# Hybrid decoder step on one core: two semaphore waits of GpSimd left out in the light slots of the differential stage

## The chip, the cores and the metric

One core of a Trainium2 chip runs the whole kernel. The metric is the device time of one execution in microseconds (us), the median of several runs; lower is better. Engines are named TensorE (PE in the profile), VectorE (DVE), ScalarE (ACT), GpSimd (POOL) and SyncE (SP). SyncE issues DMAs only.

## The reference, cut to what matters

One layer of a decoder, for a prompt of 2048 positions (one sequence, 1024 wide) and for 8 samples of one position each with 4096 cached positions. `h = RMSNorm(x)`, `z = h @ w_in`; half of the columns feed retention (4 heads), half feed differential attention (4 heads):

```
def diff_attend(q, q_pos, k, k_pos, v, lam):
    s = einsum('bqhcd,bkhcd->bhcqk', q, k) * DH_DIFF ** -0.5
    p = softmax(where(k_pos <= q_pos, s, NEG_INF))
    a = p[:, :, 0] - lam * p[:, :, 1]
    return einsum('bhqk,bkhe->bqhe', a, v)
```

Queries and keys are normalised and partly rotated first, each head's output is normalised and gated, and an output projection closes the layer. The samples attend over paged caches (`cache_k`, `cache_v`), 32 pages of 128 positions per sample; the change touches where the products of a sample's query with its cached keys are made.

## The kernel before, in words

Four stages run one after the other: set-up (norms, the samples' own projection), retention, differential attention, output projection. The retention stage has the key products of five more sample rows on GpSimd (L589 too) beside VectorE's low parts of `h` (L970 there), with no such waits in front.

**The differential stage** is a software pipeline over 64 blocks: 4 heads of 16 query blocks of 128 rows. Every engine has its own program, a loop over slots `s` = 0 to 69, and the engines meet only through counting semaphores. In slot `s` the stage projects block `s` (`products`, L1628 to L1630, 24 matmuls in fp32 split in high and low parts), scores block `a = s - 4` (its two maps, `score`, L1693 to L1696), and turns and weighs the probabilities of block `c = s - 5` (`turn_a` L1666, `weigh` L1677). Block `c` of a head has `c % 16 + 1` key blocks of 128. With at most eight its scores fit one unit of 1024 columns; with more there are two units. A slot is *light* here if block `s - 5` has one unit or does not exist, and *heavy* if it has two. Slots 0 to 12, 21 to 28, 37 to 44 and 53 to 60 are light.

**VectorE**, in a light slot, in this order: low part of the second half of `h` (`split_h(2s+1)`, L1513); gate of the last output (L1576); softmax coefficients (L1563, L1564); combination of the two maps (`combine`, L1569); low parts of query and key of block `s - 3` (`split_qk`, L1531 and L1533); low part of the first half of the next `h` (`split_h(2s+2)`, L1513); bias of the first map (L1543); the sums over the previous slot's key products (`row_keys_dve`, L596), which free their places in the ring; steps of a sample row; gate and squares of the new projection (`gate_z`, L1521 and L1525, which raises `ssq_ready`); bias of the second map (L1543).

**ScalarE** makes the high parts (L1278, L1316, L1317), the exponentials (L1357), and the copies out of PSUM; in a light slot its queue has the first exponential, then the copy of the turned probabilities (`keep_a`, L1338), then the copies of the projection (`keep_z`).

**GpSimd**, in slot `s`:

- even `s`: norm and rotary of the two blocks `s - 2` and `s - 1` (`norm_and_rope`, L1431 to the rotary, L488 to L493; it waits for `ssq_ready` of block `s - 1` and raises `roped`, for which ScalarE's `split_qk` of the next slot waits);
- odd `s`: scaling of two gates (`scale_gates`, L1461);
- every fourth slot: the closing norm of four blocks (`finish`, L1468 to L1479, with one DMA);
- in slots with cached keys: two waits, then the key products of the slot (`row_keys_pool`, L589): one multiplication of 128 x 1024 fp32 for two pages, in place in a ring of three, after the load of that place has landed.

Three samples' rows have their keys here: 16 products each, in slots 0 to 9, 23 to 34 (none in 31) and 48 to 58, two in some slots (a *pair*, one row "x2" in the timeline) and one in others. The counts are written out by hand (`DIFF_PLAN`, L755): slots 0 to 9 have 2, 2, 1, 2, 1, 2, 1, 2, 1, 2; slots 48 to 58 have 1, 2, 1, 2, 1, 2, 1, 2, 1, 2, 1. SyncE issues the row loads in the order of the plan, each as soon as its place in the ring is free (`row_load`, L579).

The two waits in front of the products say: not before VectorE has made the low parts of query and key in this slot (`qk_low`, raised by L1533), and not before it has made `split_h(2s+2)` (`half_low`, raised by L1513).

```
                if s in R.keys:
                    if is_block(s - SLAG + 1):
                        pool.wait_ge(qk_low, s - SLAG + 2)
                    pool.wait_ge(half_low, 2 * s + 3)
                row_keys_pool(pool, R, s)
```

Of the kernel before, what the change touches and what calls it, by code (L numbers as in the profile page):

```python
# [33 lines left out]
NT = SEQ // P  # L34
# [548 lines left out]
def row_keys_pool(pool, R, s):  # L583
    for r, j in R.keys.get(s, []):
        if j == 0:
            pool.wait_ge(R.q_loaded, 16 * r + 16)
        R.wait_loaded(pool, ("k", r, j))
        slot = R.slot(("k", r, j))
        pool.tensor_tensor(slot[:], slot[:], bc(R.q_row[:].unsqueeze(1), [P, 2, 512]), ALU.mult  # L589
                           ).then_inc(R.keys_times_q, 1)  # L590
# [87 lines left out]
def row_store(pool, io, R, s):  # L678
    for r in range(R.count):
        if s == R.own[r] + 1:  # L680
            row = R.first + r
            pool.wait_ge(R.row_dve, ROW_DVE * (r + 1))
            pool.dma_start(io["row_stats"][row:row + 1].rearrange("b s k -> (b s) k"), R.row_stat[r % 2][:]
                           ).then_inc(R.row_stored, 16)
            pool.dma_start(io["row_outs"][row:row + 1].rearrange("b m x -> (b m) x"), R.row_out
                           ).then_inc(R.row_stored, 16)
# [6 lines left out]
def units_of(i):  # L693
    w = (i + 1) * P
    return [w] if w <= 1024 else [1024, w - 1024]
# [3 lines left out]
SLAG = 4  # L699
OLAG = SLAG + 1  # L700
# [24 lines left out]
def is_block(a):  # L725
    return 0 <= a < TILES
# [405 lines left out]
def diff_stage(nc, io, g):  # L1132
    R = DIFF_ROWS
    with ExitStack() as ctx:
# [57 lines left out]
        qk_low = sem("qk_low")  # L1192
# [18 lines left out]
        def out_weights_at(s):  # L1211
            x = s - TILES
            return range(0) if not 0 <= x < 5 else range(4) if x == 0 else range(3 * x + 1, 3 * x + 4)
# [211 lines left out]
        def _(pool):  # L1425
            chain = Chain(pool, pool_chain)

            def norm_and_rope(b):
                pool.wait_ge(ssq_ready, 2 * b + 2)
                x_ = ssq[b % 2]  # L1430
                chain.link(pool.tensor_tensor(x_[:], x_[:], bc(g.pool_c[:, C_EPS:C_EPS + 1], [P, HC]), ALU.add))  # L1431
                rsqrt_in_loop(pool, chain, g, rq[:], x_[:], nw_t[:], nw_h[:])
                x = zqk[b % ZRING][:].rearrange("p t (s d) -> p (t s) d", d=DH)
                chain.link(pool.tensor_tensor(x, x, bc(rq[:].unsqueeze(2), [P, HC, DH]), ALU.mult))
                x4 = zqk[b % ZRING][:].rearrange("p t (s d) -> p t s d", d=DH)
                for i, last in ((0, chain.step), (1, chain.link)):
                    part = x4[:, :, 2 * i:2 * i + 2, :]
                    last(pool.tensor_tensor(part, part, bc(g.gqk[:, i:i + 1, :].unsqueeze(1), [P, 2, 2, DH]), ALU.mult))
                t = 2 * b % NT
                cos = bc(g.rope_diff[:, 0, t:t + 2, :].unsqueeze(2), [P, 2, 4, HALF_ROT])  # L1440
                sin = bc(g.rope_diff[:, 1, t:t + 2, :].unsqueeze(2), [P, 2, 4, HALF_ROT])
                rotate_small(pool, chain, x4, cos, sin, ra[:].rearrange("p (t s) d -> p t s d", t=2),
                             rb[:].rearrange("p (t s) d -> p t s d", t=2))
                pool.sem_inc(roped, 1)

            def split_w(k, c):
                n = (k - 1) * DC + c
                pool.wait_ge(w_high, n + 1)
                pool.tensor_tensor(g.w_lo[:, c, :], w_raw[n % WRAW][:], g.w_hi[:, c, :], ALU.subtract
                                   ).then_inc(w_split, 1)  # L1450

            def split_out_weights(x):
                n = W_CHUNKS + x
                pool.wait_ge(w_high, n + 1)
                pool.tensor_tensor(out_part(g.wo_lo, x), w_raw[n % WRAW][:], out_part(g.wo_hi, x), ALU.subtract
                                   ).then_inc(w_split, 1)

            def scale_gates(b):
                pool.wait_ge(z_gated, 2 * b + 2)
                at = 2 * b % GRING  # L1460
                pool.tensor_tensor(gate[:, at:at + 2, :], gate[:, at:at + 2, :],  # L1461
                                   bc(g.gout_diff[:].unsqueeze(1), [P, 2, P]), ALU.mult).then_inc(gate_scaled, 1)

            def finish(grp):
                pool.wait_ge(o_gated, GROUP * (grp + 1))
                x, y, ms, rs1 = fin_x[:], fin_y[:], o_ms[grp % 3][:], rsum[grp % 3][:, :, 0]
                eps = bc(g.pool_c[:, C_EPS:C_EPS + 1], [P, GROUP])
                chain.link(pool.tensor_tensor(x, ms, rs1, ALU.mult))  # L1468
                chain.link(pool.tensor_tensor(x, x, rs1, ALU.mult))
                chain.link(pool.tensor_tensor(x, x, eps, ALU.add))  # L1470
                rsqrt_in_loop(pool, chain, g, y, x, fin_t[:], fin_h[:])
                chain.link(pool.tensor_tensor(y, y, rs1, ALU.mult))
                at = GROUP * grp % GRING
                u = gate[:, at:at + GROUP, :]
                pool.tensor_tensor(u, u, bc(y.unsqueeze(2), [P, GROUP, P]), ALU.mult).then_inc(u_ready, 1)
                pool.wait_ge(u_ready, grp + 1)
                head, t = head_of(GROUP * grp) + NH, GROUP * grp % NT
                dst = io["u_all"].rearrange("(t p) (h e) -> p t h e", p=P, e=P)
                pool.dma_start(dst[:, t:t + GROUP, head:head + 1, :].rearrange("p t o e -> p t (o e)"), u  # L1479
                               ).then_inc(u_stored[grp % len(u_stored)], 16)  # L1480

            for s in range(SLOTS + 2):
                k, t = s // NT, s % NT
                if s % 2 == 0 and 0 <= (s - 2) // 2 < TILES // 2:
                    norm_and_rope((s - 2) // 2)
                if s % 2 == 1 and 0 <= (s - 3) // 2 < TILES // 2:
                    scale_gates((s - 3) // 2)
                done = s - OLAG - 3
                if is_block(done) and done % GROUP == GROUP - 1:
                    finish(done // GROUP)  # L1490
                if s in R.keys:
                    if is_block(s - SLAG + 1):
                        pool.wait_ge(qk_low, s - SLAG + 2)
                    pool.wait_ge(half_low, 2 * s + 3)
                row_keys_pool(pool, R, s)
                if k + 1 < NH and t == NT - 1:
                    for x in range(DC):
                        split_w(k + 1, x)
                for x in out_weights_at(s):
                    split_out_weights(x)  # L1500
                row_store(pool, io, R, s)
# [666 lines left out]
```

## Time and profile before

| | us |
|---|---|
| median of 3 runs | 1842.45 |
| lowest and highest run | 1838.42, 1847.27 |
| the profiled execution, its own time | 1850.61 |
| its span, first to last instruction | 1848.8 |
| TensorE busy in the span | 1625.2 (88%) |
| VectorE busy | 1141.9 (62%) |
| GpSimd busy | 1047.4 (57%) |
| ScalarE busy | 728.4 (39%) |
| mean granted TensorE clock | 0.945 |

The differential stage runs from about 702 us of the span on. Its slots can be counted by VectorE's L1521, of which there are 64 in it, one in each of the slots 0 to 63. In a row of the timeline stand the start, the duration, engine, line, operation, the tile written and those read, their shapes, and how many like instructions the row merges; a bracket gives the idle time of the engine before it and what ended that. An instruction that has started and stands still for another engine's access shows a long duration, not idle time.

### The profile page before, as it was taken

Reading aid. Unit: us, or ns where it says so; the run is one execution under the profiler, and the core shown is the slowest. Engines: PE = TensorE matmul, PEld = TensorE weight load, DVE = VectorE, ACT = ScalarE, POOL = GpSimd, SP = SyncE. Lnnn points to the kernel's source line nnn. Section 1 sums busy time; section 2 is a strip of 40 time slices with the busy share of each in tenths; the row PEclk is TensorE's granted clock in tenths of the full one; section 3 lists DMA queues with packets and bytes.
Section 4 is the critical chain, followed back from the end, with each engine's and each line's share of the span. In section 5 each row is a group of like instructions: output and inputs, shape, how many; then the busy total and the mean of one; then the engine's idle time right before and its main releaser. Section 6 shows DMA issues by size and latency. Waiting matters only on the chain. (4 is left out here: it accounts for less than half of the span.)

```text
span 1848.8 us, 28500 instructions
## 1 busy us (share of the span) xinstructions
PE 1625.2 (88%) x8308; PEld 1203.9 (65%) x8308; DVE 1141.9 (62%) x1947; ACT 728.4 (39%) x1947; POOL 1047.4 (57%) x1927
## 2 busy tenths in 40 slices
PE   6868889898878985899998899999997887499999
PEld 1247657566666754677776777777776765366886
DVE  2469676666675644776657888566877665234511
ACT  2333233232232322456665576556664564210010
POOL 4658676767676635885638787664888564200000
PEclk9989999899999997899999999999998998699999
DMA  8664566656747532231223221143123115153441
GB/s 298 243 195 147 160 221 193 212 151 211 221 134 244 188 119 91 92 103 43 68 90 122 86 75 52 47 132 104 44 79 101 57 52 161 37 173 135 136 137 58
DMA packets 169629, 241.00 MB, mean 130 GB/s; under 512 B 15394, under 2 KB 82091, under 8 KB 169459
## 3 DMA queue, kind: packets, MB, share of 16 engines
q1 hardware_dynamic: 137970, 205.55, 35.1%
q10 hardware_dynamic: 28432, 25.21, 4.3%
q0 software_dynamic: 3072, 8.43, 1.2%
q8 instruction: 68, 1.11, 0.3%
q14 instruction: 87, 0.70, 0.1%
HBM read 211.37 MB, written 27.76 MB: 129 GB/s over the span
## 5 line engine op out<-in xcount | busy, mean ns | idle before, releaser
L589 POOL TENSOR_TENSOR s_ring<-s_ring,s_q_row 128x1024 f32<-128x1024 f32 x128 | 310.9, 2443 | 74.6 <-DMA s_ring<-in_cache_k 34.5
L1628 PE MATMUL s_z<-g_w_hi,s_h_hi 128*128 128x512 f32 x512 | 223.6, 437 | 26.3 <-DVE s_h_lo L1513 15.1
L1071 PE MATMUL s_z<-g_w_hi,s_h_hi 128*128 128x512 f32 x512 | 228.0, 445 | 17.9 <-DVE s_h_lo L970 15.8
L1677 PE MATMUL s_o<-s_v,s_aT 128*128 128x128 f32 x1088 | 169.7, 299 | 47.7 <-ACT s_aT L1338 47.6
L1073 PE MATMUL s_z<-g_w_hi,s_h_lo 128*128 128x512 f32 x512 | 206.8, 404 | 0.0
L1072 PE MATMUL s_z<-g_w_lo,s_h_hi 128*128 128x512 f32 x512 | 205.4, 401 | 0.0
L1357 ACT ACTIVATE s_p<-s_sc,s_neg_max 128x1024 f32<-128x1024 f32 (+4 forms) x192 | 166.9, 873 | 97.4 <-DVE s_neg_max L1543 66.1
L1630 PE MATMUL s_z<-g_w_hi,s_h_lo 128*128 128x512 f32 x512 | 204.0, 398 | 0.0
L1629 PE MATMUL s_z<-g_w_lo,s_h_hi 128*128 128x512 f32 x512 | 203.3, 397 | 0.0
L1677 PEld LDWEIGHTS s_o<-s_v,s_aT 128*128 128x128 f32 x1088 | 145.4, 203 | 88.0 <-ACT s_aT L1338 85.6
L970 DVE TENSOR_TENSOR s_h_lo<-g_hT,s_h_hi 128x512 fp32r<-128x512 f32 x128 | 159.8, 1288 | 6.6 <-ACT s_h_hi L861 4.0
L1543 DVE TENSOR_REDUCE s_unit_min<-s_sc 128x1 f32<-128x1024 f32 (+7 forms) x128 | 122.3, 983 | 49.2 <-PE s_sc L1694 40.4
L596 DVE TENSOR_REDUCE s_scores<-s_ring 128x16 f32<-128x1024 f32 x128 | 150.9, 1208 | 0.7
L1071 PEld LDWEIGHTS s_z<-g_w_hi,s_h_hi 128*128 128x128 f32 x512 | 99.7, 195 | 61.6 <-issue 30.6
L1628 PEld LDWEIGHTS s_z<-g_w_hi,s_h_hi 128*128 128x128 f32 x512 | 98.9, 193 | 61.5 <-DVE s_h_lo L1513 16.1
L1338 ACT COPY s_aT<-s_turn 128x512 f32<-128x512 f32 (+3 forms) x160 | 83.2, 520 | 137.2 <-PE s_turn L1666 137.0
L1513 DVE TENSOR_TENSOR s_h_lo<-g_hT,s_h_hi 128x512 fp32r<-128x512 f32 x128 | 117.8, 921 | 22.9 <-ACT s_h_hi L1278 20.0
L1693 PE MATMUL s_sc<-s_kT,s_qT 128*128 128x512 f32 (+3 forms) x320 | 128.3, 401 | 2.0 <-ACT s_p L1357 2.0
L1569 DVE SCALAR_TENSOR_TENSOR s_p<-s_p,s_coef,s_p 128x1024 f32<-128x1024 f32 (+4 forms) x96 | 121.4, 1265 | 2.4
L1694 PE MATMUL s_sc<-s_kT,s_qT 128*128 128x512 f32 (+3 forms) x320 | 117.6, 378 | 0.0
L929 POOL TENSOR_TENSOR s_qk<-s_qk,s_turned_part 128x128 f32<-128x128 f32 x64 | 32.8, 513 | 145.6 <-DVE s_turned_part L990 145.2
L1073 PEld LDWEIGHTS s_z<-g_w_hi,s_h_lo 128*128 128x128 f32 x512 | 99.1, 193 | 23.5
(241 smaller groups left out, 3519.5 us busy)
## 6 DMA issues: line engine op xcount, KB each, us to landing
s_ring<-in_cache_k SPq DMA_DIRECT2D x256, 256.0 KB, 3.1
s_ring<-in_cache_v SPq DMA_DIRECT2D x256, 256.0 KB, 3.0
w_raw<-in_w_in SPq DMA_DIRECT2D x8, 2048.0 KB, 9.4
x_in<-in_x_prompt SPq DMA_DIRECT2D x16, 512.0 KB, 6.9
s_table<-c_rope_ret ACTq DMA_DIRECT2D x64, 128.0 KB, 3.2
s_w_raw<-in_w_in ACTq DMA_DIRECT2D x32, 256.0 KB, 3.9
u_scratch<-s_gate POOLq DMA_DIRECT2D x32, 256.0 KB, 2.6
s_u_in<-u_scratch SPq DMA_DIRECT2D x16, 512.0 KB, 5.0
```

What stands on the lines that cost most here:

```text
L589: pool.tensor_tensor(slot[:], slot[:], bc(R.q_row[:].unsqueeze(1), [P, 2, 512]), ALU.mult).then_inc(R.keys_times_q, 1)
L596: dve.tensor_reduce(R.scores[r % 2][:, 2 * j:2 * j + 2, :], R.slot(("k", r, j))[:].rearrange("p i (s f) -> p i s f", f=DH), AX, ALU.add).t ...
L970: dve.tensor_tensor(h_lo[n % 3][:], half_of_h(g, n % HALVES), h_hi[n % 3][:], ALU.subtract).then_inc(half_low, 1)
L1071: pe.matmul(b[:], hi[:, c, :], g.w_hi[:, wc, :], start=(wc == 0), stop=False)
L1072: pe.matmul(b[:], hi[:, c, :], g.w_lo[:, wc, :], start=False, stop=False)
L1073: last = pe.matmul(b[:], lo[:, c, :], g.w_hi[:, wc, :], start=False, stop=(wc == DC - 1))
L1357: act.activation(dst, score_bank[e % 2][:, 0:w], ACT.Exp, bias=neg_max[a % 2][:, m:m + 1], scale=-1.0, accum_out=sums[a % 2][:, m, u:u + 1 ...
L1628: pe.matmul(z_bank[:], hi[:, c, :], g.w_hi[:, wc, :], start=(wc == 0), stop=False)
L1629: pe.matmul(z_bank[:], hi[:, c, :], g.w_lo[:, wc, :], start=False, stop=False)
L1630: last = pe.matmul(z_bank[:], lo[:, c, :], g.w_hi[:, wc, :], start=False, stop=(wc == DC - 1))
L1677: last = pe.matmul(o_bank[:, 0:P], aT[:, x * P:(x + 1) * P], v[:, (c - i + kb) % VRING, :], start=(kb == 0), stop=(kb == i))
L1693: pe.matmul(b[:, at:at + w], qT[a % 2][:, m, :], keys, start=True, stop=False)
```

## The change: what it does

In light slots GpSimd no longer waits for `qk_low` and `half_low` before the key products; they run as soon as GpSimd reaches them and their loads have landed. In heavy slots both waits stay as they are. Key products lie in 22 light slots (0 to 9, 23 to 28, 53 to 58) and in ten heavy ones (29 to 34 without 31, and 48 to 52).

```diff
-                if s in R.keys:
-                    if is_block(s - SLAG + 1):
-                        pool.wait_ge(qk_low, s - SLAG + 2)
+                heavy = is_block(s - OLAG) and len(units_of((s - OLAG) % NT)) > 1
+                if heavy and s in R.keys:
+                    pool.wait_ge(qk_low, s - SLAG + 2)
                     pool.wait_ge(half_low, 2 * s + 3)
                 row_keys_pool(pool, R, s)
```

## Rows read from the trace of the kernel before

**Rows 1.** Stretches: us, then busy time (instructions) of PE, PEld, DVE, ACT, POOL, PEclk, DMA, GB/s.
```profile
702.00:812.00 110.00, 89.15 (x418) 70.86 (x418) 76.73 (x115) 46.61 (x142) 84.63 (x138) 0.91 0.33 104
1164.00:1248.00 84.00, 80.08 (x461) 61.82 (x462) 47.69 (x98) 47.67 (x141) 52.29 (x140) 1.00 0.31 96
```
**Rows 2.** TensorE's timeline in slot 5.
```profile
758.88 0.49 PE L1677 MATMUL s_o<-s_v,s_aT 128*128 128x128 f32 x2 [3.92 <-ACT s_aT L1338]
```
**Rows 3.** GpSimd's waits from 700 to 1500 us: us in total, times, longest.
```profile
POOL s_ring L589 <- DVE s_k_parts L1533: 18.1, 10, 5.5
POOL s_ring L589 <- DVE s_h_lo L1513: 15.3, 2, 12.8
...
POOL s_ring L589 <- POOL s_zqk L493: 4.0, 15, 0.3
```
**Rows 4.** GpSimd's timeline, key products of slots 1 (second), 3, 5, 7 and 9.
```profile
722.08 2.40 POOL L589 TENSOR_TENSOR s_ring<-s_ring,s_q_row 128x1024 f32<-128x1024 f32 x1 [2.26 <-DMA s_ring<-in_cache_k]
...
738.56 5.15 POOL L589 TENSOR_TENSOR s_ring<-s_ring,s_q_row 128x1024 f32<-128x1024 f32 x2 [0.88 <-DVE s_k_parts L1533]
...
757.87 4.71 POOL L589 TENSOR_TENSOR s_ring<-s_ring,s_q_row 128x1024 f32<-128x1024 f32 x2 [0.88 <-DVE s_k_parts L1533]
...
777.56 4.69 POOL L589 TENSOR_TENSOR s_ring<-s_ring,s_q_row 128x1024 f32<-128x1024 f32 x2 [0.88 <-DVE s_k_parts L1533]
...
797.50 4.71 POOL L589 TENSOR_TENSOR s_ring<-s_ring,s_q_row 128x1024 f32<-128x1024 f32 x2 [1.22 <-DVE s_k_parts L1533]
```
**Rows 5.** VectorE's timeline, low parts of slots 3 and 5, squares of slots 3, 5 and 7.
```profile
737.75 0.68 DVE L1513 TENSOR_TENSOR s_h_lo<-g_hT,s_h_hi 128x512 fp32r<-128x512 f32 x1
...
739.68 0.41 DVE L1525 TENSOR_REDUCE s_ssq<-s_z_sq 128x4 f32<-128x256 f32 x1
...
757.05 0.68 DVE L1513 TENSOR_TENSOR s_h_lo<-g_hT,s_h_hi 128x512 fp32r<-128x512 f32 x1
...
759.95 0.41 DVE L1525 TENSOR_REDUCE s_ssq<-s_z_sq 128x4 f32<-128x256 f32 x1
...
780.34 0.41 DVE L1525 TENSOR_REDUCE s_ssq<-s_z_sq 128x4 f32<-128x256 f32 x1
```
**Rows 6.** Timelines of GpSimd and VectorE at three pairs: 160, 361 and 987 us.
```profile
160.53 5.21 POOL L589 TENSOR_TENSOR s_ring<-s_ring,s_q_row 128x1024 f32<-128x1024 f32 x2
161.60 4.68 DVE L970 TENSOR_TENSOR s_h_lo<-g_hT,s_h_hi 128x512 fp32r<-128x512 f32 x2
...
361.06 4.71 POOL L589 TENSOR_TENSOR s_ring<-s_ring,s_q_row 128x1024 f32<-128x1024 f32 x2
361.14 6.31 DVE L970 TENSOR_TENSOR s_h_lo<-g_hT,s_h_hi 128x512 fp32r<-128x512 f32 x2
...
987.33 4.75 POOL L589 TENSOR_TENSOR s_ring<-s_ring,s_q_row 128x1024 f32<-128x1024 f32 x2
988.18 4.45 DVE L1569 SCALAR_TENSOR_TENSOR s_p<-s_p,s_coef,s_p 128x512 f32<-128x512 f32 x1
```
**Rows 7.** Timelines of GpSimd and VectorE in slot 55.
```profile
1392.65 0.91 POOL L1461 TENSOR_TENSOR s_gate<-s_gate,g_gout_diff 128x256 f32<-128x256 f32 x1
1393.52 0.25 POOL L1468 TENSOR_TENSOR s_fin_x<-s_o_ms,s_rsum 128x4 f32<-128x4 f32 x1
...
1393.63 0.68 DVE L1513 TENSOR_TENSOR s_h_lo<-g_hT,s_h_hi 128x512 fp32r<-128x512 f32 x1
```
**Rows 8.** Timelines of VectorE and GpSimd in slots 53 and 57.
```profile
1372.20 0.35 DVE L1569 SCALAR_TENSOR_TENSOR s_p<-s_p,s_coef,s_p 128x128 f32<-128x128 f32 x1
...
1373.96 0.69 DVE L1513 TENSOR_TENSOR s_h_lo<-g_hT,s_h_hi 128x512 fp32r<-128x512 f32 x1 [0.87 <-ACT s_h_hi L1278]
...
1374.79 4.75 POOL L589 TENSOR_TENSOR s_ring<-s_ring,s_q_row 128x1024 f32<-128x1024 f32 x2 [2.62 <-issue]
...
1377.87 0.41 DVE L1525 TENSOR_REDUCE s_ssq<-s_z_sq 128x4 f32<-128x256 f32 x1
...
1421.01 4.66 POOL L589 TENSOR_TENSOR s_ring<-s_ring,s_q_row 128x1024 f32<-128x1024 f32 x2 [0.88 <-DVE s_k_parts L1533]
```

## The prediction

> **What bounds the kernel now.** The profiled execution took 1850.61 us, 8.2 us above the median of the runs, 1842.45 us. The change touches only differential slots with at most eight key blocks ("light" slots), so the first view to read is the stretch table: slots 0 to 10, with key products, against the light slots of head 2, which have none. In the first TensorE is busy 89.15 of 110 us, GpSimd 84.63 and VectorE 76.73; in the second TensorE is busy 80.08 of 84 [rows 1]. So where key products run, light slots are not bound by TensorE's own work: it waits. TensorE's timeline shows for what. In slot 5 it waits 3.92 us for ScalarE's copy of the turned probabilities [rows 2], which stands in ScalarE's queue behind the first exponential, and that needs VectorE's bias reduction, queued behind VectorE's L1531, L1533 and L1513. Light slots thus hang on a ring: GpSimd's norm and rotary, ScalarE's and VectorE's split, the bias, the gate's squares (L1525), and back to GpSimd.
>
> The third view is GpSimd's waits. Before L589 it waits 18.1 us in 10 pieces for L1533 and 15.3 us in two for L1513 [rows 3]. Most light slots never wait: GpSimd comes late out of its own chain and the semaphores are already high. The light waits that last are 0.88, 0.88, 0.88 and 1.22 us in slots 3, 5, 7 and 9 [rows 4], 2.62 in slot 53 (put down to "issue") and 0.88 in slot 57 [rows 8], and the two for L1513, which are slots 0 and 1. The rest of the 18.1 us (13.4) lies in heavy slots and stays.
>
> **The change part by part.** Removed: two semaphore waits in front of L589 in 22 slots. Nothing is computed differently and no DMA moves: the ring is freed by VectorE's L596 one slot later, as before, the row loads keep their order on SP's queue, and GpSimd's own order stays, with the next slot's norm or gate scaling behind the products. What moves is the start of the product pairs, by the idle times just named. The point is what they then start on top of.
>
> *How a pair meets VectorE.* A pair (two L589) takes about 4.7 us. The same VectorE operation, 512 wide with two SBUF inputs, lasts 0.68 us alone in slot 3 [rows 5] and two of them 6.31 us beside a pair [rows 6]: it stands still while a product runs. Whether VectorE gets in between the two products depends on when it asks. Asked 0.08 us after the pair's start (361.14 against 361.06) or 0.85 us after (988.18 against 987.33), it waits through both, ending 5.3 us after the pair's start in the second case, and the pair keeps its 4.71 and 4.75 us; asked 1.07 us after (161.60 against 160.53), it gets in between, and the pair takes 5.21 us [rows 6]. I found five pairs asked before 0.85 us, all waited through, and fifteen asked between 1.07 and 2.26 us, all let in.
>
> The Trainium skill's page "SBUF — State Buffer", section "Who interferes with whom", names the cause: a VectorE instruction with two SBUF inputs contends with a GpSimd instruction that reads SBUF, and the first holds the port for the whole instruction. By the letter of that rule VectorE would get in after one product; the rows show that it does not when it asks early. That reading is a rival below.
>
> *Slots 3, 5, 7, 9, 57.* Without the wait the pair starts where GpSimd's idle began: 738.56 - 0.88 = 737.68 us in slot 3, 756.99 in slot 5 [rows 4]. VectorE asks for L1513 at 737.75 and 757.05 [rows 5], 0.06 to 0.07 us later. Who goes first? In slot 55 another GpSimd operation (L1468) follows L1461 without a wait: it starts 0.04 us before L1461 ends and 0.11 us before VectorE's L1513, and takes 0.25 us: it went first [rows 7]. So I take it that the pair goes first and L1513, asking within 0.1 us, waits through both. In slot 3 it then ends at 737.68 + 5.3 = 743.0 instead of 737.75 + 0.68 = 738.4: 4.5 us later. Bounds: nothing (VectorE first), and 4.5. Let in after one product it would lose 2.2: 2.35 for the product (half of 4.7), 0.55 for itself, less the 0.68.
>
> *What carries over.* L1525 of the slot is behind L1513, and GpSimd's next norm waits for L1525. Before, the pair ended at 743.71, 762.58 and 782.25 [rows 4] and L1525 at 740.09, 760.36 and 780.75 [rows 5]: slacks of 3.6, 2.2 and 1.5 us. Delay in a slot = delay carried in + 4.5; carried on = that less the slack. Slot 3: 4.5, carries 0.9. Slot 5: 5.4, carries 3.2. Slot 7: 7.7, carries 6.2. Slot 9: 10.7, and there the key products of the head end, TensorE waits on the bias in that slot, and nothing behind is waiting for a fixed time: **10.7 us** go through to the end. What hides part of it in slots 3 and 5 is TensorE's own wait for GpSimd's chain; in slot 9 that cover is gone.
>
> *Slot 53.* Its pair would start at 1374.79 - 2.62 = 1372.17, 0.03 us before VectorE's combination L1569 at 1372.20 [rows 8], which then waits through the pair, to about 1377.1 or 1377.2. From L1569's start to L1513's end VectorE took 2.45 us, 0.87 of them idle; the idle goes, 1.2 us of work are left behind L1569, and L1513 ends at about 1378.35 instead of 1374.65: 3.7 us. The pair ended at 1379.54 before and L1525 at 1378.28 [rows 8], a slack of 1.3, so 2.4 us reach the next even slot. Slot 57 adds its 4.5: **6.9 us**.
>
> *Slots 0 and 1.* Their first three products would start when their loads land. The fourth still waits 2.26 us for its load [rows 4], whose ring place L596 frees in slot 1, behind VectorE operations that wait for TensorE: GpSimd's first norm does not move. L1513 of slot 0 may meet the first products. Nothing, since the next thing on the ring, the first norm, is held by that load; bound 4.5, the price of one meeting.
>
> *Single products and head 1.* Fifteen of the single products stand directly behind GpSimd's own rotary, 4.0 us of idle in all [rows 3], and no pair of slots 23 to 28 shows a wait: nothing. TensorE's granted clock is 0.91 where it waits and 1.00 where it does not [rows 1]; longer waits can add matmuls at the lower level (1.2 GHz): I take nothing, bound 3 us.
>
> **Sum:** 10.7 + 6.9 = 17.6 us on 1850.6, 1868.2 us for the profiled execution; scaled to the median (1842.45 / 1850.61), **1860 us**.
>
> **The rivals.** *VectorE let in after one product:* at each pair L1513 loses 2.2 us, not 4.5. Slots 3 and 5 then carry nothing on, since 2.2 is within their slacks; slot 7 carries 0.7, slot 9 comes to 2.9, slot 53 still carries 2.4, slot 57 adds 2.2: 7.5 us, 1850 us. For it: the fifteen pairs where VectorE was let in. Against: none of those was asked before 1.07 us. Chance 0.14. This is where the Trainium skill's rule, a lock for one instruction, would lead.
>
> *The collision does not happen:* VectorE keeps its turn from L1533 to L1513, the pair starts some 0.1 us earlier than now, as if the wait were still there. Only slot 53 shifts, and 2.4 us reach the end: 1845 us. The margin of 0.06 to 0.1 us is small enough for this; against it stands slot 55 [rows 7]. Chance 0.10.
>
> *Not slower: GpSimd is the bound.* In slots 3 to 9 GpSimd is busy nearly without a break, 19 to 20 us from pair to pair [rows 4]; if each idle time removed came straight off the ring, 3 x 0.88 + 1.22 + 2.62 + 0.88 = 7.4 us would go, 1835 us, and somewhat more with slots 0 and 1. It decides if VectorE's L1513 is through before the pair starts or costs less than 0.9 us in a slot. Against: the idle time removed is a fifth of the price of one meeting. Chance 0.07.
>
> **How the numbers follow.** About 0.5% (9.2 us, so 1833 to 1852) is what a measurement of this kernel can tell from no change. The forecast has 0.66, nearly all of it above 1852; a larger loss, where L1569 is caught too in slots 5, 7 and 9 (up to 0.7 each), slots 0 and 1 cost 4.5, slot 53 passes all of its 3.7 on and the clock costs 3, goes to 1870 and over: 0.03 beyond the range. Slower: 0.63 of the forecast, 0.06 of the first rival, 0.03 beyond, 0.72. Same: 0.03 + 0.08 + 0.10 + 0.03 of the last rival, 0.24. Faster: 0.04. The range, 1845 to 1870, leaves out the last rival, half of the second and the 0.03.
>
> **What would show it.** In the changed profile L1513 in slots 3, 5, 7, 9 and 57 lasts some 5 us instead of 0.68, L1569 of slot 53 about 4.8 instead of 0.35; pairs stay near 4.75 us (5.2 would mean that VectorE was let in). GpSimd's waits before L589 for L1533 fall to five, about 13.3 us. TensorE's wait for ScalarE's copy in slots 5, 7 and 9 grows from 3.92 us (slot 5) to 5 and more, and the stretch from slot 3 to slot 10 is some 11 us longer; slots 13 to 52 keep their lengths. Short L1513 in those slots would make the forecast wrong, and so would unchanged slot lengths behind long ones.

## The result and the profile after

| | before | after |
|---|---|---|
| median of 4 runs, us | 1841.29 | 1864.94 |
| lowest and highest, us | 1838.42, 1847.27 | 1861.38, 1865.17 |
| ratio, 95% interval | | 1.0120, 1.0091 to 1.0148 |
| profiled execution: own time, span, us | 1850.61, 1848.8 | 1864.77, 1863.0 |
| differential stage, us | 800.7 | 823.1 |

The change costs 23.7 us by the medians. The stage is counted here from TensorE's first L1628 (703.31 us before, 699.38 after) to the end of VectorE's last L1521 (1503.97 and 1522.45); it grew by 22.4 us. The profiled executions differ by only 14.2 us, because that of before lost some 8 us outside this stage, most of its distance from its median (9.3). So the stage is what has to be explained, and slots are measured by the ends of L1521. Every engine's instructions run in the same order as before.

Three stretches hold the loss. The view by stretches, TensorE alone: us, length, busy (matmuls), granted clock, DMA share, GB/s. Before, slots 3 to 10, 25 to 28, 53 to 58:

```profile
727.50:811.60 84.10, 69.03 (x344) 0.92 0.31 99
997.70:1048.10 50.40, 41.44 (x227) 0.97 0.31 99
1366.70:1438.20 71.50, 58.79 (x303) 0.90 0.29 90
```

The same slots after:

```profile
723.90:821.10 97.20, 74.35 (x344) 0.84 0.28 86
1008.60:1063.60 55.00, 41.66 (x227) 0.91 0.30 91
1380.80:1456.70 75.90, 60.55 (x302) 0.89 0.28 85
```

They are 13.1, 4.6 and 4.4 us longer, 22.1 together. In slots 3 to 10 the same 344 matmuls took 5.3 us more, at a granted clock of 0.84 in place of 0.92; the other 7.8 us are idle time of TensorE. All other slots are as before, but for slots 0 (+0.4), 16 (+1.4) and 45 (-1.6); slots 16 and 45 jump by as much between kernels below that treat them alike, with the granted clock (slot 16: 1.00 before, 0.90 after). The two stretches of [rows 1] after, all engines in the order given there:

```profile
702.00:812.00 110.00, 83.98 (x370) 66.42 (x370) 76.76 (x99) 40.64 (x125) 80.13 (x131) 0.84 0.31 97
1164.00:1248.00 84.00, 81.05 (x475) 63.42 (x474) 50.13 (x109) 49.49 (x142) 53.65 (x140) 1.00 0.27 82
```

VectorE is as busy in the first as before (76.76 against 76.73 us) with 99 instructions in place of 115: part of its busy time is standing still.

GpSimd's and VectorE's timelines of after in slots 3, 5, 7, 9 and 53, and at the pair of slot 55, show where; they answer to [rows 4, 5, 8]:

```profile
734.02 5.16 POOL L589 TENSOR_TENSOR s_ring<-s_ring,s_q_row 128x1024 f32<-128x1024 f32 x2
734.13 2.84 DVE L1513 TENSOR_TENSOR s_h_lo<-g_hT,s_h_hi 128x512 fp32r<-128x512 f32 x1
...
752.44 4.91 POOL L589 TENSOR_TENSOR s_ring<-s_ring,s_q_row 128x1024 f32<-128x1024 f32 x2
752.68 2.47 DVE L1533 TENSOR_TENSOR s_k_parts<-s_zqk,s_k_parts 128x128 fp32r<-128x128 f32 x1
755.07 2.82 DVE L1513 TENSOR_TENSOR s_h_lo<-g_hT,s_h_hi 128x512 fp32r<-128x512 f32 x1
...
773.92 5.03 POOL L589 TENSOR_TENSOR s_ring<-s_ring,s_q_row 128x1024 f32<-128x1024 f32 x2
773.98 2.73 DVE L1569 SCALAR_TENSOR_TENSOR s_p<-s_p,s_coef,s_p 128x384 f32<-128x384 f32 x1
776.63 2.60 DVE L1531 TENSOR_TENSOR s_q_parts<-s_zqk,s_q_parts 128x256 fp32r<-128x256 f32 x1
...
797.24 2.40 POOL L589 TENSOR_TENSOR s_ring<-s_ring,s_q_row 128x1024 f32<-128x1024 f32 x1
797.98 2.33 DVE L1569 SCALAR_TENSOR_TENSOR s_p<-s_p,s_coef,s_p 128x640 f32<-128x640 f32 x1
799.83 2.74 POOL L589 TENSOR_TENSOR s_ring<-s_ring,s_q_row 128x1024 f32<-128x1024 f32 x1 [0.19 <-DMA s_ring<-in_cache_k]
800.24 2.61 DVE L1531 TENSOR_TENSOR s_q_parts<-s_zqk,s_q_parts 128x256 fp32r<-128x256 f32 x1
...
1386.17 4.80 POOL L589 TENSOR_TENSOR s_ring<-s_ring,s_q_row 128x1024 f32<-128x1024 f32 x2
1386.25 2.47 DVE L1569 SCALAR_TENSOR_TENSOR s_p<-s_p,s_coef,s_p 128x128 f32<-128x128 f32 x1
1388.64 2.61 DVE L1531 TENSOR_TENSOR s_q_parts<-s_zqk,s_q_parts 128x256 fp32r<-128x256 f32 x1
...
1416.03 4.70 POOL L589 TENSOR_TENSOR s_ring<-s_ring,s_q_row 128x1024 f32<-128x1024 f32 x2
1416.06 5.23 DVE L1569 SCALAR_TENSOR_TENSOR s_p<-s_p,s_coef,s_p 128x512 f32<-128x512 f32 x1
```

An operation that has to stand still behind a product is called caught here. In slots 3, 5, 7, 9 and 53 the first product catches a VectorE operation, VectorE is let in between the two products, does that one operation, and in all but slot 3 its next one with two SBUF inputs is caught by the second product. (In slot 9 the second product first waits 0.19 us for its page, so this slot can't tell whether VectorE would have been let in without that.) In slot 53, L1569 is 2.47 us instead of 0.35 and L1531 2.61 instead of 0.42 (the same slot before): 2.1 and 2.2 us. Slot 57 looks like slot 5 (L1533 2.46, L1513 2.82). From then on VectorE is too late for GpSimd. The pair of slot 55 is another case: VectorE's L1569 asks 0.03 us after its start and stands still through both products. It did so before too (4.53 us, asking 0.77 us after the start), and so did the L1569 behind the pair of slot 23 (4.45 us in both kernels; [rows 6] has that of before).

Catches as such are not new, then. In slot 3 the second product of the pair at 738.56 [rows 4] caught one before the change as well:

```profile
741.39 2.60 DVE L1531 TENSOR_TENSOR s_q_parts<-s_zqk,s_q_parts 128x256 fp32r<-128x256 f32 x1
```

What the two-input operations of VectorE took beyond the shortest of the same shape, where that is over 0.4 us, adds up to 12.9 us in slots 3 to 10 before and to 23.1 us after. GpSimd's waits from 700 to 1500 us (us in total, times, longest), first after:

```profile
POOL s_ssq L1431 <- DVE s_ssq L1525: 146.2, 18, 17.5
POOL s_ring L589 <- DMA s_ring<-in_cache_k: 17.7, 3, 9.9
POOL s_ring L589 <- DVE s_k_parts L1533: 14.8, 5, 7.0
```

and the row of before that answers to the first:

```profile
POOL s_ssq L1431 <- DVE s_ssq L1525: 115.3, 12, 18.2
```

The waits for L1533 went from ten (18.1 us, [rows 3]) to five, as the change means. In return GpSimd waits 30.9 us longer for VectorE's squares: 25.7 us in six new places, and most of the rest at the start of slot 12. GpSimd's timeline has the largest of the new ones at the start of slot 10:

```profile
807.64 0.20 POOL L1431 TENSOR_TENSOR s_ssq<-s_ssq,g_pool_c 128x8 f32<-128x8 f32 x1 [5.07 <-DVE s_ssq L1525]
```

The waits for the loads (17.7 us, all but the 0.19 of slot 9) are slots 0 and 1, where the first products now start when their pages land; those slots are 0.4 us longer in all.

TensorE's timeline, after, in slots 5 and 9 [rows 2]:

```profile
759.04 0.79 PE L1677 MATMUL s_o<-s_v,s_aT 128*128 128x128 f32 x2 [4.49 <-ACT s_aT L1338]
...
806.08 2.08 PE L1677 MATMUL s_o<-s_v,s_aT 128*128 128x128 f32 x8 [3.67 <-ACT s_aT L1338]
```

and slot 9 before:

```profile
799.79 1.16 PE L1677 MATMUL s_o<-s_v,s_aT 128*128 128x128 f32 x8 [1.32 <-ACT s_aT L1338]
```

Slot 9 shows both halves of the loss at once: the wait for ScalarE's copy is 2.35 us longer, and the eight matmuls behind it take 2.08 us in place of 1.16, at the lower of the two clock levels (1.2 GHz): the granted clock of these 2.08 us is 0.50, that of the 1.16 us before 1.00.

### The profile page after: what moved, and what is told of

Its sections match the earlier page's. It is cut to its first block and busy times, and to the rows that moved or that the text cites. A ratio compares the mean times of both kernels' runs of the same rounds, so it can differ in the third digit from the quotient of the medians.

```text
span 1863.0 us, 28479 instructions
## 1 busy us (share of the span) xinstructions
PE 1622.5 (87%) x8308; PEld 1202.9 (65%) x8308; DVE 1167.4 (63%) x1947; ACT 728.5 (39%) x1947; POOL 1045.3 (56%) x1927
## 5 line engine op out<-in xcount | busy, mean ns | idle before, releaser
L589 POOL TENSOR_TENSOR s_ring<-s_ring,s_q_row 128x1024 f32<-128x1024 f32 x128 | 311.6, 2449 | 65.2 <-DMA s_ring<-in_cache_k 46.9
L1628 PE MATMUL s_z<-g_w_hi,s_h_hi 128*128 128x512 f32 x512 | 225.2, 440 | 27.2 <-DVE s_h_lo L1513 14.3
L970 DVE TENSOR_TENSOR s_h_lo<-g_hT,s_h_hi 128x512 fp32r<-128x512 f32 x128 | 164.9, 1328 | 7.4 <-ACT s_h_hi L861 4.8
L1513 DVE TENSOR_TENSOR s_h_lo<-g_hT,s_h_hi 128x512 fp32r<-128x512 f32 x128 | 127.3, 995 | 28.2 <-ACT s_h_hi L1278 25.3
L1628 PEld LDWEIGHTS s_z<-g_w_hi,s_h_hi 128*128 128x128 f32 x512 | 99.6, 195 | 62.3 <-DVE s_h_lo L1513 15.2
L1569 DVE SCALAR_TENSOR_TENSOR s_p<-s_p,s_coef,s_p 128x1024 f32<-128x1024 f32 (+4 forms) x96 | 130.6, 1361 | 2.4
L1073 PEld LDWEIGHTS s_z<-g_w_hi,s_h_lo 128*128 128x128 f32 x512 | 99.3, 194 | 23.7
```

Source lines behind the costliest of these rows:

```text
L970: dve.tensor_tensor(h_lo[n % 3][:], half_of_h(g, n % HALVES), h_hi[n % 3][:], ALU.subtract).then_inc(half_low, 1)
L1073: last = pe.matmul(b[:], lo[:, c, :], g.w_hi[:, wc, :], start=False, stop=(wc == DC - 1))
L1628: pe.matmul(z_bank[:], hi[:, c, :], g.w_hi[:, wc, :], start=(wc == 0), stop=False)
```

## The experiments

All are edits of the kernel before, if nothing else is said. The order is: which slots, which wait, and then what a meeting costs.

### Which slots (e4_free_head0, e5_free_head1, e6_free_head3)

The waits are left out in the light slots of one head only.

```diff
-                if s in R.keys:
+                if s in R.keys and s > 9:                 # e4
+                if s in R.keys and not 23 <= s <= 28:     # e5
+                if s in R.keys and not 53 <= s <= 58:     # e6
```

> Waits left out in slots 0 to 9 only. Measure: from TensorE's first L1628 to the end of the last L1521, 800.7 us before and 823.1 after. Theory (VectorE's two-input operations stand still behind the products): the whole loss of slots 0 to 10 comes back, +13.4 us, so 814 us. Rival (GpSimd's earlier first products and ring loads set it off in slots 0 to 2 and everything later is a consequence): also about +13 here, but then the two other parts alone give nothing. Rival (only waits that were visible before count): 7.4 - 2.62 - 0.88 of visible wait lies here, loss as in the theory.

> Waits left out in slots 23 to 28 only, where GpSimd showed no idle time in front of a pair before. Theory: the wait is needed though no idle time shows, because in slot 25 VectorE's L1513 and GpSimd's L1461 and pair ask almost together; L1513 lasts about 6 us and the stage grows by 4 to 6 us (to 805 to 807). Rival (only visible waits count, and slot 25 of the changed kernel was a consequence of what went before): 800.7, L1513 of slot 25 at 0.7 us. Either way slots 0 to 22 are as before.

> Waits left out in slots 53 to 58 only. Theory: L1569 and L1531 of slot 53 and L1533 and L1513 of slot 57 each stand behind one product, +4.5 us (805 us), as the changed kernel lost in these slots. Rival (later losses follow from earlier ones): 800.7.

Measured against shared runs of before (median 1846.42): e4 1856.63 us, ratio 1.0051 (1.0025 to 1.0077); e5 1848.31, 1.0007 (0.9982 to 1.0031); e6 1850.36, 1.0021 (0.9995 to 1.0047). The medians add up to 16.0 of the 23.7 us, and the intervals are wide enough for the rest. The intervals of e5 and e6 alone don't leave out no change; where these two lose is read from their profiles. There the slots in question are longer by 10.8 (e4, slots 3 to 10; 13.4 were expected), 4.3 (e5, slots 25 to 28) and 2.8 us (e6, slots 53 to 58; 4.5 were expected, but in slot 57 L1513 alone is caught, 2.82 us). Of the long VectorE rows above, e5 has only L1513 of slot 25 (5.99 us) beyond what before has, and e6 only rows in slots 53 and 55 to 57.

e4's profiled execution was its second fastest (1850.27), and its whole stage is only 1.7 us longer than that of before. The stretches by TensorE show why, e4's slots 3 to 10 and 59 to 63:

```profile
728.20:823.10 94.90, 73.53 (x344) 0.87 0.28 88
...
1444.50:1507.50 63.00, 60.42 (x355) 1.00 0.14 46
```

and before's slots 59 to 63:

```profile
1438.20:1504.00 65.80, 62.02 (x355) 0.97 0.14 44
```

Slots 59 to 63, far from the edit, ran the same 355 matmuls in 63.0 us at a clock of 1.00 instead of 65.8 at 0.97; slots 53 to 58 gained 3.6 in the same way (0.95 against 0.90). Such jumps come in single slots of all kernels here (slot 13: 14.9 us at 0.93 before, 13.4 at 1.00 in e4), and in e5 they go the other way: its stage is 8.0 us longer, 2.3 of that in slot 59. There is one profile of each kernel, so that a jump of a slot which the edit leaves alone is taken for spread between executions; that is the reason that slot lengths are read beside the clock.

e5 decides a question of its own: no wait showed idle time in slots 23 to 28 before, and yet leaving them out makes slot 25 longer by 5.2 us. GpSimd's and VectorE's timelines in slot 25, before:

```profile
1006.45 0.68 DVE L1513 TENSOR_TENSOR s_h_lo<-g_hT,s_h_hi 128x512 fp32r<-128x512 f32 x1
1006.55 1.15 POOL L1461 TENSOR_TENSOR s_gate<-s_gate,g_gout_diff 128x256 f32<-128x256 f32 x1
1007.67 4.66 POOL L589 TENSOR_TENSOR s_ring<-s_ring,s_q_row 128x1024 f32<-128x1024 f32 x2
```

and after (e5 has the same durations to within 0.01 us):

```profile
1017.27 5.99 DVE L1513 TENSOR_TENSOR s_h_lo<-g_hT,s_h_hi 128x512 fp32r<-128x512 f32 x1
1017.38 0.74 POOL L1461 TENSOR_TENSOR s_gate<-s_gate,g_gout_diff 128x256 f32<-128x256 f32 x1
1018.06 4.63 POOL L589 TENSOR_TENSOR s_ring<-s_ring,s_q_row 128x1024 f32<-128x1024 f32 x2
```

L1513 is shown to start 0.10 us ahead of the gates in both. With a wait behind the gates L1513 goes first and the gates stand; without it the gates and both products go first. Before, the semaphore was high when the gates had ended, so that no idle time showed; the wait held the order all the same.

### Only the pairs (e1_odd_wait)

Waits stay in odd light slots, where the pairs are, and are left out in even ones.

```diff
-                if s in R.keys:
+                heavy = is_block(s - OLAG) and len(units_of((s - OLAG) % NT)) > 1
+                if s in R.keys and (heavy or s % 2 == 1):
```

> Waits kept in odd light slots (the pairs), left out in even ones (single products, and the first pair of slot 0). Theory: only the pairs meet VectorE's chain, because an even slot's product comes out of GpSimd's norm after the semaphores are high: 800.7 us, within 1. Rival (every product that runs earlier costs): a good part of the 22.4 us, above 805.

Measured: 1844.13 us, ratio 0.9976 (0.9948 to 1.0004), a stage of 802.6 us. That is 1.9 us above before, where 1 was allowed for; slots 8 to 10 are 1.9 us longer. The waits of the even slots guard nothing that the medians show. The loss is in the odd slots, but for these 1.9 us at most.

### Which of the two waits (e2_half_only, e3_qk_only)

In light slots one wait is left out: that for L1533 in e2, that for L1513 in e3.

```diff
                 if s in R.keys:
-                    if is_block(s - SLAG + 1):
+                    if heavy:                             # e2
                         pool.wait_ge(qk_low, s - SLAG + 2)
-                    pool.wait_ge(half_low, 2 * s + 3)
+                    if heavy:                             # e3
+                        pool.wait_ge(half_low, 2 * s + 3)
```

> Light slots wait for VectorE's L1513 (half_low) alone; the wait for L1533 (qk_low) is left out there. Theory: VectorE makes L1533 ahead of L1513 in every light slot, so the second wait alone keeps the order of the kernel before, and the stage keeps its 800.7 us within the 2 us or so by which single slots jump between executions. Rival (each of the two waits holds something of its own back): a loss of some us in slots 3 to 9, 25 and 57, in part of the 22.4 us that the changed kernel lost.

> Light slots wait for VectorE's L1533 (qk_low) alone; the wait for L1513 (half_low) is left out there. Theory (the loss is a sum of single VectorE operations, each caught by one product): L1531, L1533 and the combination L1569 of the slot are past when the pair starts, so only L1513 can be caught, for 2.2 us where it is let in after one product and 4.5 where it is not. The slacks of slots 3 and 5 (3.6 and 2.2 us) swallow the smaller price; slots 7, 9, 25 and 57 give 2.2 each at most by that, 5 to 9 us in all, so a stage of 806 to 810 us, and L1513 there shows 2.8 us. Rival 1 (L1513 always waits through both, the step as it was predicted): 4.5 in each and the carry of 10.7 us in slots 3 to 9, a stage of 818 us or more, and L1513 shows 5.2 us. Rival 2 (VectorE keeps its turn from L1533 to L1513): as before, 800.7 us, L1513 at 0.68.

Measured: e2 1842.54 us, ratio 0.9985 (0.9959 to 1.0012), stage 797.9; e3 1848.59, 1.0009 (0.9982 to 1.0035), stage 801.3. Either wait alone does the work of both. (e2's stage is 2.7 us shorter than that of before by jumps of slots 0, 13 and 45, 4.2 us together, less 1.6 the other way in slot 29.) For e3 the second rival holds and the theory falls. Slot 5 of e3, VectorE and GpSimd (its L1515 is L1513 of before):

```profile
757.90 0.68 DVE L1515 TENSOR_TENSOR s_h_lo<-g_hT,s_h_hi 128x512 fp32r<-128x512 f32 x1
758.06 5.08 POOL L589 TENSOR_TENSOR s_ring<-s_ring,s_q_row 128x1024 f32<-128x1024 f32 x2 [0.23 <-DVE s_k_parts L1535]
```

L1515 starts 0.16 us ahead of the pair, goes first, and the pair stands for some 0.4 us (5.08 in place of 4.7). Slots 3, 7, 9 and 57 read the same, at 0.15 to 0.16 us. In slot 53 L1513 asked 0.80 us after the pair's start and was caught once (2.15 us); that slot is 0.5 us longer. After the change the pair of slot 3 started 0.11 us ahead of L1513, and L1513 stood for 2.2 us. Between the two cases lie 0.27 us.

### Short products (e7_tiny_wait, e8_tiny_free)

Before (e7) and after (e8), with the products of the stage cut to 16 of 1024 elements.

```diff
-        pool.tensor_tensor(slot[:], slot[:], bc(R.q_row[:].unsqueeze(1), [P, 2, 512]), ALU.mult
+        part = slot[:, :, 0:wide]
+        pool.tensor_tensor(part, part, bc(R.q_row[:, 0:wide].unsqueeze(1), [P, 2, wide]), ALU.mult
...
-                row_keys_pool(pool, R, s)
+                row_keys_pool(pool, R, s, wide=8)
```

> The kernel before, with each key product of the differential stage cut to 16 of its 1024 elements per partition, which leaves out nearly all of the samples' key products there; waits, loads and counts stay. It is the base for e8_tiny_free. Both theories: GpSimd's products shrink from 2.4 us to some 0.1 to 0.2 us, so GpSimd's chain in slots 3 to 9 and 53 to 57 gets some 4 us shorter per pair and the stage is shorter than 800.7 us, by 10 to 40 us.

> The changed kernel, with the same cut (16 of 1024 elements, nearly all of the key products of the stage left out). Theory (the loss is VectorE standing still for whole products): a product of 0.2 us can hold a VectorE operation for no longer than that, so the stage is within 2 us of that of e7_tiny_wait, or shorter. Rival (running ahead costs by itself: by the order of GpSimd's work, the ring's loads or the memory traffic at other times): most of the 22.4 us stays, a stage at least 10 us longer than that of e7_tiny_wait.

Measured: e7 1817.72 us, stage 766.5; e8 1817.42, stage 767.5. The 22.4 us are gone: running ahead costs nothing when a product is short. So it is the length of the products, standing in VectorE's way, that costs. The stretch of slots 3 to 10, e7:

```profile
729.60:799.30 69.70, 65.78 (x344) 0.98 0.39 119
```

and e8:

```profile
725.30:793.20 67.90, 64.50 (x344) 1.00 0.41 122
```

Against the 84.1 us of before, slots 3 to 10 are 14 us shorter even where the waits are kept. The whole products cost time there too: they hold up GpSimd's own chain, and they catch VectorE (12.9 us before by the count above, 1.2 in e7). The run doesn't tell these two apart.

### Products in halves (e9_half_wait, e10_half_free)

Before (e9) and after (e10), with two instructions of 128 x 512 for each product.

```diff
...
+        for i in range(pieces):
+            at = slice(512 // pieces * i, 512 // pieces * (i + 1))
+            last = pool.tensor_tensor(slot[:, :, at], slot[:, :, at],
+                                      bc(R.q_row[:, at].unsqueeze(1), [P, 2, 512 // pieces]), ALU.mult)
+        last.then_inc(R.keys_times_q, 1)
...
+                row_keys_pool(pool, R, s, pieces=2)
```

> The kernel before with each key product of the differential stage made as two instructions of 128 x 512 in place of one of 128 x 1024; waits as before. It is the base for e10_half_free. A whole product takes 2.35 to 2.4 us, so a half should take some 1.2 us and four of them 4.8 to 5.0. VectorE operations that are caught by a product of the kernel before too (2.60 us of L1531 in slot 3) can get in after half the time. Both theories: a stage of 795 to 802 us.

> The changed kernel with the products in halves as in e9_half_wait. Theory (a VectorE operation that comes late stands still until the one GpSimd instruction under way has ended, and each catch costs what is left of that instruction): each catch costs about 1.1 us in place of 2.2, and the loss against e9_half_wait is about half of the 22.4 us of the stage, 6 to 13 us; L1513 in slot 3 and the like show 1.6 to 1.9 us in place of 2.84. Rival 1 (GpSimd keeps the access through instructions that follow each other): four halves hold VectorE as long as two wholes, the loss stays at 18 us or more, and L1513 shows 2.8 or 5.2 us. Rival 2 (VectorE is caught more often the more instructions there are, so the sum stays the same): 18 us or more, with more short catches in the rows.

Measured: e9 1852.49 us, ratio 1.0047 (1.0019 to 1.0076), stage 805.0, some 3 us above what was expected; e10 1847.87, 1.0026 (1.0003 to 1.0050), stage 806.9. In the light slots of head 0 the size of a catch is as the theory has it. Slot 9 of e10, GpSimd and VectorE (its L1536 and L1516 are L1533 and L1513 of before):

```profile
795.27 5.64 POOL L591 TENSOR_TENSOR s_ring<-s_ring,s_q_row 128x512 f32<-128x512 f32 x4
795.52 1.37 DVE L1536 TENSOR_TENSOR s_k_parts<-s_zqk,s_k_parts 128x128 fp32r<-128x128 f32 x1
796.81 1.76 DVE L1516 TENSOR_TENSOR s_h_lo<-g_hT,s_h_hi 128x512 fp32r<-128x512 f32 x1
```

L1536 takes 1.37 us instead of 0.28 and L1516 1.76 instead of 0.68: 1.1 us each, half of 2.2, and VectorE is let in after each half. What the expectation had wrong is the loss, which does not halve but nearly vanishes (1.9 us in the stage, none in the medians): in slots 3 to 8 e10 is as short as before (0.2 us less), and 5.5 us lost in slots 9 and 10 are nearly all of the 6.2 us that its stage is longer than that of before. That the slacks swallow catches of 1.1 us fits slots 3 to 8; it isn't shown by itself.

The first rival, GpSimd keeping the access through instructions that follow each other, is not what slot 9 shows, but at other pairs of the same kernel it is. The pair of slot 27, GpSimd and VectorE:

```profile
1041.54 5.02 POOL L591 TENSOR_TENSOR s_ring<-s_ring,s_q_row 128x512 f32<-128x512 f32 x4
1041.69 5.44 DVE L1516 TENSOR_TENSOR s_h_lo<-g_hT,s_h_hi 128x512 fp32r<-128x512 f32 x1
```

VectorE asks 0.15 us after the first half's start and stands through all four. The pair of slot 55 reads the same (5.72 us of L1534, which is L1531 of before). Halves help only where VectorE is let in between them.

### Only the second product waits (e11_second_waits)

An edit of the kernel after: in light slots the first product runs free, the second of a pair waits for both.

```diff
-                if heavy and s in R.keys:
...
+                def held(i):
+                    if i == 0 if heavy else i == 1:
+                        if is_block(s - SLAG + 1):
+                            pool.wait_ge(qk_low, s - SLAG + 2)
+                        pool.wait_ge(half_low, 2 * s + 3)
+                row_keys_pool(pool, R, s, held)
```

> In light slots the first product of a slot runs free, as in the changed kernel, and the second of a pair waits for L1533 and L1513, as in the kernel before; heavy slots as before. Theory (the loss is one catch of about 2.2 us by the first product and one by the second): with the first alone running ahead, VectorE loses 2.2 us in a pair's slot, which the slacks of slots 3 and 5 swallow, and GpSimd's pair is then no earlier at its end, since the second has to wait: slots 7, 9, 25, 53 and 57 give 1 to 2.5 us each, so a stage of 804 to 813 us. Rival 1 (all of the loss comes with the first catch, which lets everything else run late): 818 us or more. Rival 2 (all of it comes from pairs that hold VectorE through both): as before, 800.7 us, or a few us shorter since half of each pair is made in GpSimd's idle time.

Measured: 1858.17 us in four runs, ratio 1.0100 (1.0045 to 1.0156); the profiled execution is the fastest of the four (1850.64), with a stage of 802.0 us. Slots 3 and 25, GpSimd and VectorE (its L591, L1518 and L1463 are L589, L1513 and L1461):

```profile
735.27 2.40 POOL L591 TENSOR_TENSOR s_ring<-s_ring,s_q_row 128x1024 f32<-128x1024 f32 x1
735.38 2.83 DVE L1518 TENSOR_TENSOR s_h_lo<-g_hT,s_h_hi 128x512 fp32r<-128x512 f32 x1
...
1006.51 3.69 DVE L1518 TENSOR_TENSOR s_h_lo<-g_hT,s_h_hi 128x512 fp32r<-128x512 f32 x1
1006.61 0.74 POOL L1463 TENSOR_TENSOR s_gate<-s_gate,g_gout_diff 128x256 f32<-128x256 f32 x1
1007.30 2.34 POOL L591 TENSOR_TENSOR s_ring<-s_ring,s_q_row 128x1024 f32<-128x1024 f32 x1
```

One catch of 2.15 us in slot 3 (2.83 less 0.68), one of 3.0 in slot 25, one of 2.1 in slot 57; these slots are 2.1, 3.0 and 2.0 us longer, 7.1 together, and slot 9 is 1.2 longer. The theory has the size of a catch right and the places in part: slot 3 did not swallow its catch, slots 7 and 53 lost next to nothing, though each has a catch (L1531 2.61 us, L1569 2.49 us). The stage lies 2 us below the 804 to 813 that were expected. In the profiled execution 7.1 us are offset by slots that jumped the other way (13, 28, 33 and 45). What the runs lose lies between that and the loss of the change; that the second product carries the other part is how the rows of after read, and is not measured by these four runs.

### One product in each slot (e12_spread0)

The waits stay; the first row's products are spread out, and its value pages come later.

```diff
-    (spread(0, [2, 2, 1, 2, 1, 2, 1, 2, 1, 2]), 9, spread(14, [1, 0, 1, 1, 1, 1, 1, 1, 1])),
+    (spread(0, [2, 2, 1, 2, 1, 1, 1, 1, 1, 1, 1, 1, 1]), 12, spread(17, [1, 1, 2, 1, 2, 1])),
```

> The kernel before, waits and all, with another plan for the first sample row: one product in each of slots 5 to 12 (2, 2, 1, 2, 1, 1, 1, 1, 1, 1, 1, 1, 1) in place of pairs in slots 5, 7 and 9, and that row's value pages in slots 17 to 22 (1, 1, 2, 1, 2, 1) in place of 14 to 22. Theory (a pair holds up GpSimd's own chain in the light slots also where it waits for VectorE, as the 34 us shorter stage with cut products says): slots 5 to 9 are 4 to 9 us shorter in all, and some of it is given back in slots 10 to 12 or 17 to 22, so a stage of 792 to 798 us, a version faster than both. Rival (the products cost the same wherever they lie, or the value pages at twice the rate hold TensorE up): 800.7 us or more.

Measured: 1853.15 us, ratio 1.0055 (1.0023 to 1.0087), stage 808.4. Slots 5 to 9 are 4.1 us shorter, as expected, and slots 10 to 13 another 3.1, of which 1.5 is the jump of slot 13 (1.00 in place of 0.93). But slots 20 and 22 are 7.5 us longer each: they now begin with the value pages of the slots where the plan has two (19 and 21). TensorE's waits from 700 to 1560 us show a part of it:

```profile
PE s_row L673 <- DMA s_ring<-in_cache_v: 11.3, 3, 3.8
```

Two of the three waits, 7.5 us together, stand in these two slots. The other half of their 15 us is TensorE's busy time: eight more matmuls stand in each than before, and the granted clock of the two slots is 0.85 and 0.79 in place of 1.00. The rival on the value pages holds. No version here that makes all the products beats the kernel before by more than the interval.

## Why the prediction was right, and where its steps were not

The forecast was slower, 1860 us in a range of 1845 to 1870, and 1864.94 came out. The mechanism, pairs that go ahead of VectorE and hold it up, is right. That the size came out within 5 us is in part luck: the price of a pair was right for a wrong reason, the idle time was put too high in head 0, and two terms put at nothing made up for it. Step by step:

**The pair meets VectorE: right.** GpSimd's product goes first at leads of 0.06 to 0.11 us in slots 3, 7 and 53, as read from slot 55 [rows 7]. e1 and the profiles of e4 to e6 show that the loss is in the odd slots of the three heads, e8 that it is the length of the products.

**"L1513, asking within 0.1 us, waits through both": failed in the slots that it was meant for.** Asked 0.06 to 0.24 us after the pair's start, VectorE was let in after one product in slots 3, 5, 7, 53 and 57; these pairs took 4.8 to 5.2 us. It stood through all that GpSimd had in a row at the pair of slot 55 (5.23 us, asked at 0.03) and in slot 25 (5.99 us, through gates and both products). So asking early, from which the step was read, does not decide it. The rows show one other difference. The five pairs that let VectorE in start directly behind the gates (L1461). Those of this stage that held it through both, slots 23 and 55 after and slots 23, 27 and 55 before, stand behind the DMA of the closing norm (L1479); the five pairs that the prediction counted were these three and two of the retention stage, and none behind the gates. Slot 25, behind the gates, does not fit. What in the chip makes the difference is open. The Trainium skill's page "SBUF — State Buffer", section "Who interferes with whom", tells of a lock for one instruction. Slots 3, 5, 7, 53 and 57 and the halves in slot 9 of e10 agree with it, the pair of slot 55 (5.23 us), slot 25 (5.99 us) and slot 27 of e10 (5.44 us) do not.

So the first rival had the rule right for the pairs that count, and its time was still wrong, because it counted one catch of 2.2 us per pair. The next operation in VectorE's list is caught by the second product, so that a pair stops VectorE for 4.3 to 4.4 us in slots 5, 7, 53 and 57, which is nearly the 4.5 of the forecast, for another reason. (That rival's sum also keeps 2.4 us for slot 53, which is the price of standing through both products: with one product L1569 ends about 1374.9 and L1513 about 1376.1, 1.5 us late, and 0.2 are left behind the slack of 1.3. Its sum would be 5.3 us and not 7.5.)

**The carry through slots 3 to 9, 10.7 us: too large as idle time, too small in all.** TensorE's idle time there grew by 7.8 us. Slot 3 had one catch of 2.2, not 4.5. That the cover is gone in slot 9 is seen in TensorE's wait there (3.67 us in place of 1.32) and in GpSimd's of 5.07 us in front of slot 10.

**"Longer waits can add matmuls at the lower level: I take nothing, bound 3 us": mis-sized.** It was 5.3 us in slots 3 to 10 alone and 1.8 in slots 53 to 58. In slot 10 the clock was 0.85 in place of 1.00, and the slot 13.8 us in place of 10.6. With 7.8 of idle time this term makes up the 13.1 us.

**"No pair of slots 23 to 28 shows a wait: nothing": failed,** 4.6 us after, 4.3 in e5. The step took the lack of idle time in front of a wait for the lack of an effect. The same reading was safe only for single products (e1).

**Slots 53 and 57, 6.9 us: mis-sized,** 4.4. L1569 of slot 53 was caught by 2.1 us, not 4.5, with L1531 behind it; slots 53, 54 and 57 are 2.4, 1.7 and 4.3 us longer, and slots 55, 56 and 58, 2.6, 0.6 and 0.6 us shorter, gave part back.

**Slots 0 and 1, nothing: right** (+0.4), and so are the heavy slots. GpSimd's waits for L1533 fell to five, with 14.8 us for the 13.3 foreseen.

By terms, then: 10.7 + 6.9 + 0 + 0 = 17.6 foreseen; 7.8 + 5.3 in head 0, 4.4 in head 3 and 4.6 in head 1 measured, 22.1. Idle time alone would have left the forecast too high in head 0; the clock and head 1, both put at nothing, make up for that and more. The rivals "collision does not happen" and "GpSimd is the bound" are out: e3 shows what the first would have looked like, a pair 0.16 us behind L1513, and that takes a wait.

## What to carry to other kernels

Before a semaphore wait is removed because it costs little or no idle time, look at what runs on the other engine in the microseconds behind it: a wait can hold an order between two engines that share access to SBUF even where the profile shows no idle time for it, and it costs about 2.2 us per caught operation here to lose that order, against 0.9 us of idle time saved. Where two long GpSimd instructions stand back to back, count one catch for each of them where VectorE is let in between, and the whole of both where it is not (5.2 and 6.0 us here); read from the trace which it is at that place, not at another. Halving the instructions halves a catch where VectorE is let in (1.1 us), and did not where it is not (5.4 us through four halves); neither kernel with halves was faster than the one before. And where an added wait falls on TensorE, add the matmuls behind it at the lower clock.

## What was not expected of the hardware

- **A wait that shows no idle time decides who goes first.** In slot 25 L1513 is shown 0.09 to 0.11 us ahead of the gates in nine kernels. In the six with the pair waiting (before, e1, e2, e3, e4, e6) it took 0.68 us and the gates 1.14 to 1.16; in the three with GpSimd's next product free to follow (after, e5, e11) it took 3.69 to 5.99 us and the gates 0.74. What in the chip makes the difference is open; no run here tells.
- **Being let in between two products isn't certain, and asking early doesn't decide it.** L1513 of slot 25 stood through three GpSimd instructions, L1569 behind the pair of slot 55 through two (5.23 us, asked at 0.03 us), and in e10 L1516 behind the pair of slot 27 through four halves (5.44 us), while slots 3, 5, 7, 53 and 57 let VectorE in after one product, asked at 0.06 to 0.24 us.
- **Single slots are 1.5 to 3.5 us longer or shorter, with the granted clock, from one kernel's profile to another's,** where the edits leave them alone (slot 13: 14.9 us at 0.93 before, 13.4 at 1.00 in e4; slot 58: 13.7 at 0.84, 10.2 at 1.00), so that a profiled execution's total can hide most of an effect (e4: 10.8 us lost in its slots, 1.7 in the stage).
